# A decoder layer on eight cores: projections and output of neighbouring token groups placed between attention steps, rope scores of head pairs on row halves

## The chip, the cores and the metric

One Trainium2 chip, all 8 cores, each with 4 of the 32 sequences and no exchange between cores. The metric is the device time in microseconds (us) of the slowest core. Engines of a core: PE (TensorE, matmuls), DVE (VectorE), ACT (ScalarE), POOL (GpSimd), SP (SyncE, here only DMA issues). Each engine works its own instruction list strictly in the order written and waits on semaphores. The profile gives TensorE's granted clock as a share: 1.00 is 2.4 GHz, 0.50 is 1.2 GHz.

## What is computed

For each sequence of 2048 tokens with 1024 channels:

```python
x_q, x_kv, k_rope_raw, gate_a, u_pool, gate_b = split(x @ w_in)      # 512, 256, 64, 512, 512, 512
q  = rms_norm(x_q) @ w_uq      # 4 heads x (128 nope + 64 rope)
kv = rms_norm(x_kv) @ w_ukv    # 4 heads x (128 k + 128 v)
p  = softmax(causal((q_nope . k_nope + rope(q_rope) . rope(k_rope)) * scale))
y_a = (p @ v) * silu(gate_a)
y_b = ((window_mean(u_pool) - u_pool) @ pool_w[group]) * pool_scale * silu(gate_b)   # windows 2, 4, 8, 16
out = layer_norm(alpha * x + concat(y_a, y_b) @ w_out) * ln_g + ln_b
```

## The kernel before

Weights lie in SBUF as bf16. Tokens go in groups of 512 (`TG`), four to a sequence (`tg` 0 to 3), sixteen to a core. The order of work is written out by hand; the helper `op` puts the semaphore waits that buffers require in front of each instruction. Per group, one after the other:

- Input projection (`inproj_chunk`, L357): 19 chunks of 128 output columns, 8 matmuls of 512 tokens each: u, gate a, gate b, x_q, x_kv, k_rope. ACT evicts from PSUM (Copy, Silu, Square); DVE makes the pooling windows (L380, L390). Sums of squares by matmuls with ones (L420, L425, L429).
- Queries (L486): per head two chunks of 4 matmuls, the second with rope columns and their rotation, so that one multiplication by a table (L493) makes 128 rows, and the score contracts 128 rows with a doubled key `kdup`. Keys and values (L498, L507, evicted by DVE at L501, L510), pooling weights (L517, L519).
- Attention, head by head, key block by key block: score matmuls nope (L559) and rope (L562), on a diagonal block a matmul that adds a mask (L566), exp by ACT (L568), and two steps later the value matmuls (L537), four of 129 columns for a full block. A full block has 512 queries, the four diagonal blocks of a head 512, 384, 256 and 128. Group `tg` has 4·tg full and 4 diagonal blocks per head.
- The next group's x is transposed by PE (`emit_xT`, L337, L340), then the attention output (L583, L585). Output projection (L595, 64 matmuls), residual and statistics (L599, L603, L606), three small ACT steps, then normalisation, gain and bias on DVE (L621, L624, L626), which run beside the next group's input projection. Stores are issued by SP.

POOL issues casting loads and computes nothing in the loop. PSUM has 8 banks, taken in rotation by `next_bank` from a list (`ringA` of five, `ringS` of four, `ringC` of eight).

Of the kernel before, what the change touches and what calls it, by code (L numbers as in the profile page):

```python
# [6 lines left out]
F32 = mybir.dt.float32  # L7
# [100 lines left out]
def build_nc(nseq=NSEQ):  # L108
    nc = bass.Bass("TRN2", target_bir_lowering=False)
# [18 lines left out]
    cst_mats = din("cst_mats", [128, 3, 128])  # L128
    out = nc.dram_tensor("out", [nseq, S, D], F32, kind="ExternalOutput").ap()

    with ExitStack() as es:
# [101 lines left out]
        xb_sem = [dsem(f"xbf{i}") for i in range(4)]

        def load_xbf(si, tg):
            for tt in range(4):
                t0 = tg * TG + tt * 128
                dma(POOL, xb_sem[tt], xbf[:, tt, :], x[si, t0:t0 + 128, :], writes=[bf(f"xbf{tt}")])

        load_xbf(0, 0)  # L240
        w_in_v = w_in.rearrange("(kc p) c -> p kc c", p=128)
        SEG = {}
        for (nm, dst, src, n) in (("kr", C_KR, 768, 64), ("u", C_U, 1344, 512), ("ga", C_GA, 832, 512), ("gb", C_GB, 1856, 512),
                                  ("xq", C_XQ, 0, 512), ("xkv", C_XKV, 512, 256)):
            dma(POOL, dsem("w_in_" + nm), w_in_bf[:, :, dst:dst + n], w_in_v[:, :, src:src + n], writes=[bf("w_in_" + nm)])
            for c in range(dst, dst + n, 128):
                SEG[c] = [bf("w_in_" + nm)]
        SEG[C_KR] = [bf("w_in_kr"), bf("w_in_rot")]

        d_st1, d_st2, d_st3 = dsem("stage1"), dsem("stage2"), dsem("stage3")  # L250
        stg_uq = Vaug_flat[:, 0:4 * 768 * 2].bitcast(F32).rearrange("p (k c) -> p k c", k=4)
        stg_ukv = Kn_flat[:, 0:2 * 1024 * 2].bitcast(F32).rearrange("p (k c) -> p k c", k=2)
        stg_pw = kdup[:, 0:1024].bitcast(F32).rearrange("p (g c) -> p g c", g=4)
        xr_sem = [dsem(f"xres{i}") for i in range(4)]
        pos_sem = dsem("pos")
        st_sem = [dsem(f"st{i}") for i in range(4)]

        state = {"bank": 0, "pt": 0}
# [6 lines left out]
        ringA = [0, 1, 5, 6, 7]  # L265
        ringC = [0, 1, 2, 3, 4, 5, 6, 7]
        ringS = [0, 1, 2, 3]

        XT_ALL = [bf(f"xT{tt}_{half}") for tt in range(4) for half in range(2)]

        def build_table(si, tg):
            tok0 = tg * TG
            dma(SP, pos_sem, posi[:], positions[si:si + 1, tok0:tok0 + TG].broadcast_to([128, TG]), writes=[bf("scrX")])
            op(DVE, lambda: nc.vector.tensor_copy(out=tabu[:], in_=posi[:]), reads=[bf("scrX")], writes=[bf("tabu")])
            op(DVE, lambda: nc.vector.tensor_scalar(out=tabu[:], in0=tabu[:], scalar1=cols[:, 0:1], scalar2=cols[:, 1:2],
                                                    op0=ALU.mult, op1=ALU.add),
               reads=[bf("tabu"), bf("consts")], writes=[bf("tabu")])
            op(DVE, lambda: nc.vector.tensor_copy(out=posi[:], in_=tabu[:]), reads=[bf("tabu")], writes=[bf("scrX")])
            op(DVE, lambda: nc.vector.tensor_copy(out=tabT[:], in_=posi[:]), reads=[bf("scrX")], writes=[bf("tabT")])
            op(DVE, lambda: nc.vector.tensor_tensor(out=tabu[:], in0=tabu[:], in1=tabT[:], op=ALU.subtract),  # L280
               reads=[bf("tabT"), bf("tabu")], writes=[bf("tabu")])
            op(DVE, lambda: nc.vector.scalar_tensor_tensor(out=tabu[:], in0=tabu[:], scalar=0.5, in1=tabu[:],
                                                           op0=ALU.is_gt, op1=ALU.subtract),
               reads=[bf("tabu")], writes=[bf("tabu")])

        def table_sin():
            op(ACT, lambda: nc.scalar.activation(out=tabT[:], in_=tabu[:], func=AF.Sin, scale=-6.2831845),
               reads=[bf("tabu")], writes=[bf("tabT")])

        def prep_weights():  # L290
            load_slow_consts()
            dma(SP, d_st1, stg_uq, w_uq.rearrange("(kc p) c -> p kc c", p=128), writes=[bf("Vstage")])
            dma(SP, d_st2, stg_ukv, w_ukv.rearrange("(kc p) c -> p kc c", p=128), writes=[bf("Kstage")])
            dma(SP, d_st3, stg_pw, pool_w.rearrange("g c d -> c g d"), writes=[bf("kdstage")])
            op(DVE, lambda: nc.vector.tensor_scalar(out=w_in_bf[:, :, C_ROT:C_ROT + 32], in0=w_in_bf[:, :, C_KR + 32:C_KR + 64],  # L295
                                                    scalar1=-1.0, scalar2=None, op0=ALU.mult),
               reads=[bf("w_in_kr")], writes=[bf("w_in_rot")])
            op(DVE, lambda: nc.vector.tensor_copy(out=w_in_bf[:, :, C_ROT + 32:C_ROT + 64], in_=w_in_bf[:, :, C_KR:C_KR + 32]),
               reads=[bf("w_in_kr")], writes=[bf("w_in_rot")])
# [384 lines left out]
```

How the kernel before makes its waits and increments, by code:

```python
def _wait_deps(E, reads, writes):  # L57
    deps = []
    for b in reads:
        if b.w is not None:
            deps.append(b.w)
    for b in writes:
        if b.w is not None:
            deps.append(b.w)
        deps.extend(b.r.values())
    for t in deps:
        if t.eng is E and E.is_pe:
            continue
        if E.seen.get(t.key, 0) >= t.val:
            continue
        E.h.wait_ge(t.sem, t.val)
        E.seen[t.key] = t.val
# [12 lines left out]
def op(E, fn, reads=(), writes=(), inc=True):  # L85
    _wait_deps(E, reads, writes)
    ins = fn()
    if inc:
        E.n += 1
        ins.then_inc(E.sem, 1)
        tok = Tok(E.sem, E.name, E.n, E)
    else:
# [15 lines left out]
def build_nc(nseq=NSEQ):  # L108
# [514 lines left out]
                       reads=[bf(f"xres{xs}"), bf(f"mvb{xs}"), bf(f"mvc{xs}")], writes=[bf(f"xres{xs}")])  # L623
                    op(DVE, lambda xs=xs: nc.vector.tensor_tensor(out=xres[:, xs, :], in0=xres[:, xs, :], in1=lng_bc[:], op=ALU.mult),
                       reads=[bf(f"xres{xs}"), bf("consts")], writes=[bf(f"xres{xs}")])
                    op(DVE, lambda xs=xs: nc.vector.tensor_tensor(out=xres[:, xs, :], in0=xres[:, xs, :], in1=lnb_bc[:], op=ALU.add),
                       reads=[bf(f"xres{xs}"), bf("consts")], writes=[bf(f"xres{xs}")])
                    dma(SP, st_sem[xs], out[si, t0:t0 + 128, :], xres[:, xs, :], reads=[bf(f"xres{xs}")])
        while tail_pending:
            tail_pending.pop(0)()
        for xs in range(4):
            nc.sync.wait_ge(st_sem[xs].sem, st_sem[xs].n)
    return nc
```

## Time and profile before

| | us |
|---|---|
| median of 3 runs | 1600.43 |
| the runs | 1595.66, 1600.43, 1720.3 |
| span of the profiled execution, slowest core | 1588.4 |
| spans of its 8 cores | 1580.6 to 1588.4 |
| PE, DVE, ACT, POOL busy | 1446.7, 1016.6, 735.9, 41.7 |

The span runs from the first to the last instruction; the runs' time has a little around it as well. Busy time of PE is the sum of modelled matmul durations that overlap, so the distance between the starts of neighbouring matmuls tells its rate.

### The profile page before, as it was taken

How to read it: one execution, taken by the hardware profiler on the slowest of the kernel's cores; microseconds unless marked ns; L12 is line 12 of the kernel's file. 1: busy time of each engine (PE TensorE's matmuls, PEld its weight loads, DVE VectorE, ACT ScalarE, POOL GpSimd, SP SyncE). 2: the span in 40 equal slices, each digit the busy share in tenths (PEclk: the TensorE clock that was granted, in tenths of full speed). 3: DMA queues.
4: the chain of work that ended last, by engine and by line, in shares of the span. 5: the costliest groups of instructions: out<-in, count | busy, mean ns of one | idle time of the engine just before them, and what ended most of it. 6: DMA issues, size and time to landing. Idle time of an engine off the chain costs nothing.

```text
span 1588.4 us, 27584 instructions; the slowest of 8 cores (1580.6 to 1588.4 us)
## 1 busy us (share of the span) xinstructions
PE 1446.7 (91%) x8992; PEld 737.5 (46%) x8992; DVE 1016.6 (64%) x1850; ACT 735.9 (46%) x1393; POOL 41.7 (3%) x81
## 2 busy tenths in 40 slices
PE   1959998999999989998998999999899899999994
PEld 1424453645544454453644445464454445445462
DVE  1288677385478767567177876738537876856717
ACT  0413543646552544543834354374565254454382
POOL 2000000000000000000000000000000000000000
PEclk9969999999999999999999999999999999999997
DMA  9923122120131312022022212213012121300201
GB/s 141 206 52 101 39 54 87 28 107 8 28 113 28 113 28 106 8 41 100 2 67 73 72 69 41 100 23 112 8 28 107 34 106 29 112 8 14 93 2 53
DMA packets 40747, 100.88 MB, mean 64 GB/s; under 512 B 6176, under 2 KB 11936, under 8 KB 40608
## 3 DMA queue, kind: packets, MB, share of 16 engines
q1 hardware_dynamic: 23968, 75.29, 13.2%
q0 software_dynamic: 16640, 23.83, 10.1%
q8 instruction: 76, 1.25, 0.3%
q14 instruction: 63, 0.52, 0.1%
HBM read 89.37 MB, written 33.55 MB: 77 GB/s over the span
## 4 chain that ended last, share of the span: by engine, by line
PE 73%; DVE 13%; issue 6%; DMA 4%; ACT 3%; DVEq 0%; SPq 0%; ACTq 0%
PE pb L360 28%; PE pb L595 13%; PE pb L537 9%; PE pb L559 7%; PE pb L562 7%; PE pb L486 4%; DVE Vaug L510 2%; DVE Kn L501 2%; DMA kdup<-pool_w 2%; DVE yT L519 2%; DVE qr L493 2%; DVE xT L340 1%; DVE qn L490 1%; PE pb L337 1%; DMA gq<-q_norm_g 1%
## 5 line engine op out<-in xcount | busy, mean ns | idle before, releaser
L360 PE MATMUL pb<-xT,w_in_bf 128*128 128x512 bf16 x2432 | 542.4, 380 | 1.0 <-DVE w_in_bf L295 1.0
L568 ACT ACTIVATE pT<-pb,smalls 128x512 bf16<-128x512 f32 (+3 forms) x640 | 372.2, 625 | 275.7 <-PE pb L562 175.8
L360 PEld LDWEIGHTS pb<-xT,w_in_bf 128*128 128x128 bf16 x2432 | 236.9, 98 | 284.1 <-issue 4.7
L559 PE MATMUL pb<-qn,Kn 128*128 128x512 bf16 (+3 forms) x640 | 230.8, 361 | 19.8 <-DVE yT L519 18.6
L537 PE MATMUL pb<-Vaug,pT 128*128 128x129 bf16 x2176 | 233.7, 223 | 11.3 <-DVE rs L545 2.7
L562 PE MATMUL pb<-qr,kdup 128*128 128x512 bf16 (+3 forms) x640 | 230.6, 360 | 0.0
L595 PE MATMUL pb<-w_out_bf,yT 128*128 128x512 bf16 x1024 | 223.6, 379 | 1.4 <-DVE yT L585 1.2
L537 PEld LDWEIGHTS pb<-Vaug,pT 128*128 128x128 bf16 x2176 | 160.6, 99 | 134.0 <-issue 49.1
L545 DVE RECIPROCAL rs<-pb 128x2 f32<-128x2 f32 x128 | 21.7, 170 | 272.5 <-PE pb L537 269.7
L595 PEld LDWEIGHTS pb<-w_out_bf,yT 128*128 128x128 bf16 x1024 | 99.0, 98 | 120.4 <-issue 2.6
L610 ACT ACTIVATE mv<-mv,smalls 128x1 f32<-128x1 f32 x64 | 19.0, 297 | 287.5 <-DVE mv L606 287.5
L486 PE MATMUL pb<-xq_bf,w_uq_bf 128*128 128x512 bf16 x512 | 116.3, 385 | 15.4 <-DVE scrX L456 14.3
L599 DVE SCALAR_TENSOR_TENSOR xres<-xres,pb 128x512 f32<-128x512 f32 x128 | 88.0, 687 | 29.8 <-PE pb L595 23.5
L603 DVE BATCH_NORM_STATS2 stats<-xres 128x6 f32<-128x512 f32 x128 | 88.8, 694 | 13.9 <-DVE xres L599 0.9
L486 PEld LDWEIGHTS pb<-xq_bf,w_uq_bf 128*128 128x128 bf16 x512 | 49.3, 99 | 74.9 <-issue 20.1
L624 DVE TENSOR_TENSOR xres<-xres,lng_bc 128x1024 f32<-128x1024 f32 x64 | 78.4, 1225 | 7.1 <-DVE xres L621 0.5
L626 DVE TENSOR_TENSOR xres<-xres,lnb_bc 128x1024 f32<-128x1024 f32 x64 | 78.4, 1225 | 6.7
L559 PEld LDWEIGHTS pb<-qn,Kn 128*128 128x128 bf16 x640 | 64.0, 100 | 35.9 <-issue 30.1
L337 PE MATMUL pb<-mats_bf,xbf 128*128 128x128 bf16 x512 | 40.5, 223 | 38.5 <-DVE xT L340 27.9
L380 DVE TENSOR_TENSOR pws<-pws 128x512 f32<-128x512 f32 (+1 forms) x96 | 66.9, 696 | 10.0
L456 DVE TENSOR_TENSOR scrX<-pb,tabT 128x512 f32<-128x512 f32 x16 | 11.1, 691 | 95.5 <-PE pb L360 95.5
L405 ACT ACTIVATE sgb<-pb 128x512 bf16<-128x512 f32 x64 | 38.3, 598 | 72.2 <-PE pb L360 72.2
(85 smaller groups left out, 1374.7 us busy)
## 6 DMA issues: line engine op xcount, KB each, us to landing
xres<-x SPq DMA_DIRECT2D x64, 512.0 KB, 5.9
out<-xres SPq DMA_DIRECT2D x64, 512.0 KB, 3.0
xbf<-x POOLq DMA_DIRECT2D x64, 256.0 KB, 6.0
w_in_bf<-w_in POOLq DMA_DIRECT2D x4, 1024.0 KB, 33.4
scrX<-positions SPq DMA_DIRECT2D x16, 256.0 KB, 3.3
w_out_bf<-w_out POOLq DMA_DIRECT2D x1, 2048.0 KB, 54.5
Vaug<-w_uq SPq DMA_DIRECT2D x1, 1536.0 KB, 17.3
Kn<-w_ukv SPq DMA_DIRECT2D x1, 1024.0 KB, 23.5
```

The source lines that it names most:

```text
L360: op(PE, lambda kc=kc, bi=bi: nc.tensor.matmul(banks[bi][:], lhsT=w_in_bf[:, kc, c0:c0 + 128], rhs=xT[:, kc, :], start=(kc == 0), stop=(kc ...
L380: op(DVE, lambda dst=dst, src=src, lo2=lo2, sh=sh, L=L: nc.vector.tensor_tensor(out=dst[:, lo2:L], in0=src[:, lo2:L], in1=src[:, lo2 - sh: ...
L486: op(PE, lambda kc=kc, bi=bi, h=h, c0=c0: nc.tensor.matmul(banks[bi][:], lhsT=w_uq_bf[:, kc, h, c0:c0 + 128], rhs=xq_bf[:, kc, :], start=( ...
L537: op(PE, lambda ql=ql, pb=pb, gcol=gcol: nc.tensor.matmul(banks[pb][:, gcol:gcol + 129], lhsT=pT[:, slot, ql * 128:(ql + 1) * 128], rhs=Va ...
L559: op(PE, lambda bi=bi, kb=kb, c0=c0, h=h: nc.tensor.matmul(banks[bi][:, c0:TG], lhsT=Kn[:, h, kb * 128:(kb + 1) * 128], rhs=qn[:, h, c0:TG ...
L562: op(PE, lambda bi=bi, kb=kb, c0=c0, h=h, j=j: nc.tensor.matmul(banks[bi][:, c0:TG], lhsT=kdup[:, kb * 128:(kb + 1) * 128], rhs=qr[:, h, c ...
L568: op(ACT, lambda bi=bi, slot=slot, c0=c0: nc.scalar.activation(out=pT[:, slot, c0:TG], in_=banks[bi][:, c0:TG], func=AF.Exp, bias=zero_col ...
L595: op(PE, lambda c=c, bi=bi, half=half, tt=tt: nc.tensor.matmul(banks[bi][:], lhsT=yT[:, c, tt * 128:(tt + 1) * 128], rhs=w_out_bf[:, c, ha ...
L599: op(DVE, lambda bi=bi, half=half, xs=xs: nc.vector.scalar_tensor_tensor(out=xres[:, xs, half * 512:(half + 1) * 512], in0=xres[:, xs, hal ...
L603: op(DVE, lambda half=half, xs=xs: nc.vector.bn_stats(out=stats[:, xs, half * 6:(half + 1) * 6], in_=xres[:, xs, half * 512:(half + 1) * 5 ...
L624: op(DVE, lambda xs=xs: nc.vector.tensor_tensor(out=xres[:, xs, :], in0=xres[:, xs, :], in1=lng_bc[:], op=ALU.mult), reads=[bf(f"xres{xs}" ...
L626: op(DVE, lambda xs=xs: nc.vector.tensor_tensor(out=xres[:, xs, :], in0=xres[:, xs, :], in1=lnb_bc[:], op=ALU.add), reads=[bf(f"xres{xs}") ...
```

## The change

One kernel text is replaced by another with the same tiling. The work of a group is cut in two phases, and new functions carry the pieces.

- `g_phase(i)`: gate b, k_rope, rope queries, nope queries, transposes of attention output i-1, loads of x rows for its residual, gate a.
- `merge(attn_steps(i), b_units(i))`: the attention of group i, and between its steps the units of `b_units`: u of group i, x_q and x_kv of i+1 with their sums, the rope table, the output projection of i-1, keys and values of i+1, the layer norm of i-1. `merge` spreads the units by the costs written in the code.
- Attention goes by head pairs. Per step two nope scores, then two rope scores that contract 64 rows each, one on rows 0 to 63 and one on rows 64 to 127. The mask is a POOL `affine_select` on the exponentials. Three PSUM banks for scores, three for values, two (`RING_B`) for units, five (`RING_G`) for `g_phase`.
- Rope queries: two chunks for all heads, then DVE multiplications by cosine and sine and eight sums of 32 partitions.
- `pool_w` is folded into the u columns of `w_in` once (`fold_u`); the window works on the product.
- x^T arrives from the host in a second layout, so PE transposes no x; weights arrive in partition order.
- Value eviction goes from DVE to ACT, normalisation from DVE to ACT, gain and bias from DVE to POOL.

```diff
-        ringA = [0, 1, 5, 6, 7]
-        ringC = [0, 1, 2, 3, 4, 5, 6, 7]
-        ringS = [0, 1, 2, 3]
+        RING_B = [6, 7]
+        RING_G = [6, 7, 0, 1, 2]
+        PVB = [3, 4, 5]
...
+        def unit_kr(i, ring):
...
+            bi = chunk(C_KR, i, ring)
+            tt(scr[0:64, 0, 0:TG], banks[bi][0:64, :], cs[0:64, 0, :], ALU.mult, [bbuf[bi], bf("cs0")], [SCR[0]])
+            tt(scr[0:64, 1, 0:TG], banks[bi][64:128, :], cs[64:128, 1, :], ALU.mult, [bbuf[bi], bf("cs1")], [SCR[1]])
+            tt(kdup[0:64, sl], scr[0:64, 0, 0:TG], scr[0:64, 1, 0:TG], ALU.add, [SCR[0], SCR[1]], [bf(f"kd{tg}")])
+            cp(kdup[64:128, sl], kdup[0:64, sl], [bf(f"kd{tg}")], [bf(f"kd{tg}")])
...
+        def unit_qrope(ring):
+            bis = []
+            for t in range(2):
+                bi = next_bank(ring)
+                bis.append(bi)
+                for kc in range(4):
+                    mm(bi, banks[bi][:], w_uqr_bf[:, kc, t, :], xq_bf[:, kc, :], kc == 0, kc == 3, XQ + [bf("w_uq")], kc == 3)
+            for t in range(2):
+                tt(cs[:, t, :], cs[:, t, :], rinvq[:], ALU.mult, [bf(f"cs{t}"), bf("rinvq")], [bf(f"cs{t}")])
+            a, b = bis
+            for k, (src, t) in enumerate(((a, 0), (b, 1), (a, 1), (b, 0))):
+                tt(scr[:, k, 0:TG], banks[src][:], cs[:, t, :], ALU.mult, [bbuf[src], bf(f"cs{t}")], [SCR[k]])
+            for h in range(4):
+                p, r = divmod(h, 2)
+                for t in range(2):
+                    tt(qr[64 * r + 32 * t:64 * r + 32 * t + 32, p, :], scr[32 * h:32 * h + 32, 2 * t, 0:TG], scr[32 * h:32 * h + 32, 2 * t + 1, 0:TG],
+                       ALU.subtract if t == 0 else ALU.add, [SCR[2 * t], SCR[2 * t + 1]], [bf(f"qr{p}")])
...
+        def ln_apply(i, t):
...
+            act(xres[:, t, :], xres[:, t, :], AF.Identity, [X, bf(f"rstd{t}"), bf(f"nmr{t}")], [X],
+                scale=rstd[:, t:t + 1], bias=nmr[:, t:t + 1])
+            tt(xres[:, t, :], xres[:, t, :], lng_bc[:], ALU.mult, [X, bf("lng")], [X], E=POOL)
+            tt(xres[:, t, :], xres[:, t, :], lnb_bc[:], ALU.add, [X, bf("lnb")], [X], E=POOL)
...
+            def step(p, kb):
...
+                for hh in range(2):
+                    h = 2 * p + hh
+                    mm(sb_[hh], banks[sb_[hh]][:, c0:TG], Kn[:, h, ksl], qn[:, h, c0:TG], True, False,
+                       [bf(f"K{kb // 4}_{h}"), bf(f"qn{h}")], False)
+                for hh in range(2):
+                    r = slice(64 * hh, 64 * hh + 64)
+                    mm(sb_[hh], banks[sb_[hh]][:, c0:TG], kdup[r, ksl], qr[r, p, c0:TG], False, True,
+                       [bf(f"kd{kb // 4}"), bf(f"qr{p}")], hh == 1)
+                for hh in range(2):
+                    P = bf(f"pT{slots[hh]}")
+                    act(pT[:, slots[hh], c0:TG], banks[sb_[hh]][:, c0:TG], AF.Exp, [bbuf[sb_[hh]]], [P], scale=SCALE)
+                    if j >= 0:
+                        ap = pT[:, slots[hh], c0:c0 + 128]
+                        op(POOL, lambda ap=ap: nc.gpsimd.affine_select(out=ap, in_=ap, pattern=[[1, 128]], compare_op=ALU.is_ge, fill=fill0,
+                                                                       base=0, channel_multiplier=-1), reads=[P], writes=[P])
...
+        def g_phase(i):
...
+            for c in range(4):
+                unit_gate(i, C_GB, sgb, "sgb", c, R)
+            unit_kr(i, R)
+            unit_qrope(R)
+            for h in range(4):
+                unit_qn(h, R)
+            if i > 0:
+                unit_oT(0, R)
+                unit_oT(1, R)
+                load_res(i - 1)
+            for c in range(4):
+                unit_gate(i, C_GA, sga, "sga", c, R)
...
+                    L.append((0.43, lambda h=h: unit_k(i + 1, h, R)))
+                    L.append((0.43, lambda h=h: unit_v(i + 1, h, R)))
+                    if i > 0:
+                        L.append((0.0, lambda h=h: ln_apply(i - 1, h)))
...
+        for i in range(NT):
+            g_phase(i)
+            merge(attn_steps(i), b_units(i))
```

The last three lines of units stand in a loop over h at the end of `b_units`. `merge` takes the next attention step or the next unit by the share of each list's cost already issued; a unit of cost 0 follows at once.

## Rows read from the trace of the kernel before

**Rows 1.** The page's first part: busy time of each engine and its share.
```profile
PE 1446.7 (91%) x8992; PEld 737.5 (46%) x8992; DVE 1016.6 (64%) x1850; ACT 735.9 (46%) x1393; POOL 41.7 (3%) x81
```

**Rows 2.** Stretches: start, groups from output projection to output projection, end; length, busy, PEclk, DMA.
```profile
0.00:36.18 36.18, 4.04 (x32) 3.12 (x33) 6.01 (x16) 0.00 (x0) 10.70 (x23) 1.00 0.99 142
36.18:122.76 86.58, 66.38 (x355) 31.45 (x356) 45.33 (x101) 27.28 (x50) 3.49 (x7) 0.86 0.65 126
...
968.90:1068.87 99.97, 95.78 (x610) 49.49 (x611) 62.91 (x114) 51.19 (x95) 2.12 (x4) 0.98 0.20 56
1068.87:1181.36 112.49, 107.33 (x708) 56.42 (x708) 63.02 (x115) 61.82 (x111) 2.12 (x4) 0.97 0.17 50
1181.36:1259.78 78.42, 72.78 (x420) 35.52 (x420) 63.25 (x118) 30.29 (x63) 2.12 (x4) 1.00 0.25 71
1259.78:1346.96 87.18, 83.81 (x515) 42.13 (x516) 62.84 (x114) 40.38 (x79) 2.09 (x4) 1.00 0.22 64
...
1554.77:1588.40 33.63, 13.98 (x67) 6.16 (x64) 26.09 (x39) 4.68 (x14) 0.00 (x0) 0.76 0.16 63
```

**Rows 3.** PE in order of time, from two places: start, length, line, form, count.
```profile
1009.46 0.38 PE L420 MATMUL pb<-sq_bf,mats_bf 128*128 128x512 bf16 x1
1009.67 1.89 PE L360 MATMUL pb<-xT,w_in_bf 128*128 128x512 bf16 x8
1011.40 0.38 PE L420 MATMUL pb<-sq_bf,mats_bf 128*128 128x512 bf16 x1
...
1175.19 0.22 PE L566 MATMUL pb<-mats_bf 128*128 128x128 bf16 x1
1175.25 0.39 PE L537 MATMUL pb<-Vaug,pT 128*128 128x129 bf16 x4
1175.48 0.27 PE L559 MATMUL pb<-qn,Kn 128*128 128x256 bf16 x1
```

**Rows 4.** Three short stretches of one group, around the start of its attention (columns as above).
```profile
1125.00:1130.00 5.00, 3.97 (x17) 1.26 (x14) 4.54 (x7) 0.00 (x0) 0.00 (x0) 1.00 0.00 0
1130.00:1135.00 5.00, 1.95 (x5) 0.58 (x6) 4.72 (x8) 0.09 (x1) 0.00 (x0) 0.72 0.01 2
1135.00:1140.00 5.00, 5.00 (x27) 2.72 (x26) 2.54 (x5) 3.42 (x6) 0.00 (x0) 0.60 0.00 0
```

**Rows 5.** Groups by line and form on DVE: busy us, mean ns, idle before.
```profile
L599 DVE SCALAR_TENSOR_TENSOR xres<-xres,pb 128x512 f32<-128x512 f32 x128 | 88.0, 687 | 29.8 <-PE pb L595 23.5 <-DVE stats L603 0.5
L624 DVE TENSOR_TENSOR xres<-xres,lng_bc 128x1024 f32<-128x1024 f32 x64 | 78.4, 1225 | 7.1 <-DVE xres L621 0.5
L490 DVE TENSOR_TENSOR qn<-pb,rinvq 128x512 bf16<-128x512 f32 x64 | 43.5, 680 | 0.8 <-PE pb L486 0.8
L459 DVE TENSOR_TENSOR kdup<-scrX,tabu 64x512 bf16<-64x512 f32 x16 | 10.9, 683 | 1.7
L461 DVE COPY kdup<-kdup 64x512 bf16<-64x512 bf16 x16 | 4.6, 288 | 1.7
```

**Rows 6.** Groups by line and form on ACT.
```profile
L568 ACT ACTIVATE pT<-pb,smalls 128x512 bf16<-128x512 f32 x448 | 293.7, 689 | 266.7 <-PE pb L562 175.8 <-PE pb L566 70.9 <-PE pb L537 16.0
L405 ACT ACTIVATE sgb<-pb 128x512 bf16<-128x512 f32 x64 | 38.3, 598 | 72.2 <-PE pb L360 72.2
L568 ACT ACTIVATE pT<-pb,smalls 128x128 bf16<-128x128 f32 x64 | 23.6, 369 | 5.5 <-PE pb L566 4.5
```

**Rows 7.** Groups by line and form on POOL.
```profile
L213 POOL MEMSET ubuf<- 128x64 f32 x1 | 0.2, 151 | 0.0
L109 POOL MEMSET const-float32-0.0<- 128x1 f32 x1 | 0.1, 98 | 0.5 <-issue 0.5
```

**Rows 8.** The one-column matmuls among PE's groups.
```profile
L429 PE MATMUL pb<-mats_bf,sq_bf 128*128 128x1 bf16 x128 | 7.7, 164 | 0.0
```

**Rows 9.** Two of PE's waits: us in total, times, longest us.
```profile
PE pb L517 <- DVE Vaug L510: 20.0, 48, 0.5
PE pb L559 <- DVE yT L519: 18.6, 13, 3.1
```

More of the change, by code:

```diff
@@ L630, in build_nc, with mm, act @@
-        while tail_pending:
-            tail_pending.pop(0)()
-        for xs in range(4):
-            nc.sync.wait_ge(st_sem[xs].sem, st_sem[xs].n)
+        def mm(bi, out_ap, lhsT, rhs, start, stop, reads, inc, **kw):
+            op(PE, lambda: nc.tensor.matmul(out_ap, lhsT=lhsT, rhs=rhs, start=start, stop=stop, **kw),
+               reads=reads, writes=[bbuf[bi]], inc=inc)
+        def act(out_ap, in_ap, func, reads, writes, **kw):
+            op(ACT, lambda: nc.scalar.activation(out=out_ap, in_=in_ap, func=func, **kw), reads=reads, writes=writes)
@@ new lines, in unit_xkv, with unit_ssq @@
+        def unit_xkv(i, c, ring):
+            bi = chunk(C_XKV + c * 128, i, ring)
+            act(xkv_bf[:, c, :], banks[bi][:], AF.Copy, [bbuf[bi]], [bf(f"xkv{c}")])
+            act(sq_bf[:, c, :], banks[bi][:], AF.Square, [bbuf[bi]], [bf(f"sq{c}")])
+        def unit_ssq(n, dst, name, ring):
+            bi = next_bank(ring)
+            for c in range(n):
+                mm(bi, banks[bi][:], ones, sq_bf[:, c, :], c == 0, c == n - 1, [bf(f"sq{c}"), bf("mats")], c == n - 1)
+            act(dst[:], banks[bi][:], AF.Ln, [bbuf[bi], bf("smalls")], [bf(name)], bias=eps_rms, scale=1.0 / (128 * n))
+            act(dst[:], dst[:], AF.Exp, [bf(name)], [bf(name)], scale=-0.5)
@@ new lines, in unit_col @@
+        def unit_col(ring):
+            bi = next_bank(ring)
+            for c in range(2):
+                for t in range(4):
+                    mm(bi, banks[bi][:, t:t + 1], sq_bf[:, c, t * 128:(t + 1) * 128], ones[:, 0:1], c == 0 and t == 0, c == 1,
+                       [bf(f"sq{c}"), bf("mats")], c == 1 and t == 3, skip_group_check=True)
+            act(rinvcol[:], banks[bi][:, 0:4], AF.Ln, [bbuf[bi], bf("smalls")], [bf("rinvcol")], bias=eps_rms, scale=1.0 / 256)
+            act(rinvcol[:], rinvcol[:], AF.Exp, [bf("rinvcol")], [bf("rinvcol")], scale=-0.5)
@@ new lines, in unit_oT @@
+        def unit_oT(half, ring):
+            bi = next_bank(ring)
+            pv = banks[bi][:].bitcast(BF16).rearrange("p (t a b) -> p t a b", t=2, a=4)
+            for t2 in range(2):
+                t = half * 2 + t2
+                for h in range(4):
+                    op(PE, lambda t=t, t2=t2, h=h: nc.tensor.transpose(out=pv[:, t2, h, :], in_=po[:, t, h * 128:(h + 1) * 128], identity=ident),
+                       reads=[bf(f"po{t}"), bf("mats")], writes=[bbuf[bi]], inc=(t2 == 1 and h == 3))
+            sl = slice(half * 256, half * 256 + 256)
+            tt(yTa[:, :, sl].rearrange("p a (t b) -> p t a b", t=2), pv, sga[:, :, sl].rearrange("p a (t b) -> p t a b", t=2), ALU.mult,
+               [bbuf[bi]] + [bf(f"sga{c}") for c in range(4)], [bf(f"yTa{half}")])
@@ L634, in build_nc @@
+        for t in range(4):
+            nc.sync.wait_ge(d_st[t].sem, d_st[t].n)
     return nc
```

811 lines of the change are left out of this document (392 added, 419 removed).

## The prediction

> **What bounds the kernel now.** I read the busy times first: PE has 91% of the span, DVE 64%, ACT 46%, and POOL nearly nothing [rows 1]. Then the stretches by group. From one output projection to the next a group takes 78.4, 87.2, 100.0 and 112.5 us for tg 0 to 3, together 378, which I take for each of the four sequences [rows 2]. PE's order of time gives its rate at clock 1.00: one matmul of L420 and eight of L360 start 1.94 us before the next one, so a 512-column matmul costs 0.2157 us; four value matmuls cost 0.23, so a short one 0.056 to 0.058 [rows 3].
>
> With these I count a floor per group. Outside attention there are 274 matmuls of 512 columns (152 in, 32 queries, 16 keys and values, 6 sums, 4 pooling, 64 out), 48 transposes and 0.2 us of small ones. In attention a diagonal set of four heads has score columns for 20 such matmuls, 16 masks, and 40 value matmuls; a full block costs two scores and four values, 0.66 us, and there are 16·tg. That is 69.5 us for tg 0 and 10.5 more for each tg: 341 us a sequence. So 37 us of 378 are stalls and low clock. The waits show where: PE waits for DVE's value eviction and pooling product before attention [rows 9]. One such stretch shows what a thin stretch does to the clock: PE is busy 1.95 of 5 us, the clock is 0.72 in it and 0.60 in the next 5 us, where PE is full again [rows 4]. That is 2.0 us lost in the full one (0.40 of 5), 3.4 with the other.
>
> PE is the bound. The change is worth the columns that it takes from PE, less the places where PE, which takes its list in order, waits for another engine.
>
> **Columns removed.** Per group: 8 query matmuls, 4 pooling, 32 transposes of x, 16 masks: 1.73 + 0.86 + 1.79 + 0.90 = 5.3 us. Rope scores: if the two halves run at the same time, half of their columns go: 5 of 10 diagonal equivalents (1.08 us) and 16·tg halves (1.73·tg). The floor becomes 63.1 + 8.8·tg, 305 us a sequence, 36 us less; 14.4 of that is the pairing, 57 us in the kernel.
>
> **Stall 1, inside `g_phase`.** DVE's list from the k_rope chunk on: 3 products and sums at 0.69 and a copy of 0.29 (2.5 with gaps of 0.1, 1.7 us over 16 times); 2 multiplications of cosine and sine by the norm, 4 products from PSUM, 8 sums on 32 partitions, each at the 0.68 to 0.69 that 512 elements cost on 128 and on 64 partitions alike [rows 5] (9.7); then the first nope query, 0.7. That is 13 us. PE after the k_rope chunk needs 1.7 for the rope queries, 3.5 for nope queries, 0.45 for the first transposes. The five banks go round: the fourth nope query takes the first rope bank, the second transpose block takes the bank of the first nope query, which DVE evicts after all the rope work. So PE stands some 2 us before the fourth query and 5.5 before that block, and gate a is queued behind it: 7.6 us a group, 114 for 15 groups. Group 0 is bounded by loads. At half clock afterwards I add the 2.0 us of the full stretch [rows 4]: 30.
>
> **Stall 2, at the end of attention.** `merge` puts the layer norm of i-1 among the last steps, from the written costs. In tg 3 POOL's list is: mask j0, gain and bias 0, mask j1, gain and bias 1, mask j2, gain and bias 2, mask j3. The value matmuls of j1 to j3, and all of the next `g_phase`, stand behind these on PE. In tg 2 the order is the same; in tg 1 two norms come between; in tg 0 none.
> POOL's prices are not in the trace. For gain or bias, 1024 elements, the low end is 1.23 us, DVE's own time for it [rows 5]. Two memsets on POOL give 0.84 ns an element and stream (151 less 98 over 63 [rows 7]); two reads and a write one after the other make 2.7 us, the two reads alone 1.8. I take 2.2, the middle of these, since they are POOL's own rows; 0.3 for a mask by the same count (0.1 to 0.4).
> The Trainium skill, "GPSIMD Engine Reference", section 3.1, says that a two-input elementwise operation on GpSimd takes about 1.96 times what it takes on VectorE. By that a gain would take 2.4 us and the sum below would be 12 us higher; no row here shows one.
> ACT comes before POOL: the statistics of the last output tile keep ACT waiting until DVE has them (2.0 us after the tile: four DVE steps and gaps), then Ln and Exp 0.5, two exps 1.4, a value eviction 0.6, the normalisation 1.0 (0.60 for 512 [rows 6] and 0.83 ns for each further element, from 689 less 369 over 384). So in tg 3 the first gain starts 5.9 us after the last output tile, and the last value matmuls 6 gains and 6 masks later, at 20.9, where PE alone would be done at 8: 12.9 lost. tg 2: 4.5 + 15 less 8, 11.5. tg 1: 4.3 + 4 gains + 4 masks less 7, 7.3. tg 0: value evictions and normalisations in turn on ACT, 1.6 a piece with two banks, 3.5. The last group has its norms earlier, 6. Over 3, 4, 4, 3 and 1 groups: 10.5 + 29 + 46 + 39 + 6 = 130. The clock after the 11 long ones: 2.0 to 3.4 each, 27.
>
> **The rest.** Sums of squares that wait for ACT, the table switch ahead of the first exp, two score steps in a row with three banks: 2.5 us a group, 37. This is an estimate; before the same kinds of wait are part of the 37. DVE gets lighter by gain, bias, normalisation, x^T and value eviction and heavier by rope and table, about 54 us a group against 63 [rows 2]; ACT gets some 70 in tg 3 against 62, both hidden under PE's 90 or more outside the two stalls. The x^T loads sit on POOL's queue ahead of the norms, and SP's loads of x rows behind the stores, each with over 20 us in hand: nothing. The fold of pool_w is 32 short matmuls under the load of weights.
>
> **Start and end.** The start is bound by loads: 142 GB/s at a DMA share of 0.99 [rows 2]. The next stretch has 126 at 0.65, 194 at a full share. Up to u some 14 MB must come, 72 to 99 us; I take 85, and 27 for what PE still has in group 0: u, the x_q and x_kv of group 1, keys, values and a small attention. So group 0 ends at 112. Before, its output projection starts at 122.8. The end: 14 us of output projection, POOL's four pairs of gain and bias after it, 30 in all, against 33.6 [rows 2].
>
> **Sum**, against the profiled span of 1588.4: start 112; floors of groups 1 to 15, 4 x 305 less 63 for group 0 and 15 for projections that no further group needs, 1142; stall 1, 114 + 30; stall 2, 130 + 27; rest 37; end 30. That is 1622. The pairing has no row: no matmul of 64 rows is in the trace. Below, all of it is gained; above, none, 57 us more. I take the middle, 28: 1650. The median of the runs lies 12 us above the profiled span, so 1662.
>
> **Rivals.**
> (a) Rope halves do not overlap, and a change between full and half array drains it. A one-column matmul takes 164 ns from start to end [rows 8], against 0.056 between starts of short ones. 320 steps with two changes each, 164 ns apiece, add 105 us to the floor with the pairing, 48 to that without gain. From 1634 (without the 28) that is 1739; the chance is real because each step of the change alternates.
> The Trainium skill, "TensorEngine Tiling (Array Packing)", section Key Properties, says both that tiles run in parallel and that a change of tiling mode drains the engine. No row here shows either.
> (b) POOL is as quick as DVE: 1.23 instead of 2.2, 58 gains on the path (4 x 4 + 6 x 4 + 6 x 3), 56 us less, and 22 less of low clock: 1584, no measurable change. Against it: POOL's rows per element.
> (c) Faster: the rope chain hides under PE. Then stall 1 goes, 144 us, and the time is 1518. It decides where DVE's 18 steps take 0.45 us on average instead of 0.68: then the wait is 3.3 us a group, and 1662 less 64 less the clock's 30 is 1568. For it: a copy of 64 partitions in bf16 takes 0.288 [rows 5]. Against it: the sums read f32, and the one on 64 partitions takes 0.683.
>
> **Chances.** About 2% is what a measurement of this kernel can tell from no change, 1568 and 1632 being the bounds. My forecast 0.42, (a) 0.16, (b) 0.20, (c) and its like 0.22. So faster 0.22, same 0.20, slower 0.58. The forecast's own range is 1632 to 1705 (without and with the pairing, 1634 and 1691, and 15 for the mask's price). The whole range goes from 1540, within (c), to 1745, above (a).
>
> **What would show it.** Stall 1: the second transpose block of each `g_phase` waits 4 to 6 us for the eviction of the first nope query, and the clock falls there. Stall 2: value matmuls wait for `affine_select`, up to 8 us at the end of tg 2 and 3 and not in tg 0; POOL's gain at 2.2. Pairing: starts of the two rope halves a few tens of ns apart, or 0.22. I am wrong if groups come out at 70, 79, 88 and 97 or less from phase to phase: then the waits were hidden, and PE's floor decides.

## The result and the profile after

| | before | after |
|---|---|---|
| median of the runs, us | 1598.05 (4) | 1837.72 (4) |
| fastest run, us | 1589.12 | 1815.12 |
| span of the profiled execution, us | 1588.4 | 1814.1 |
| PE busy, us | 1446.7 | 1427.7 |
| span less PE busy, us | 141.7 | 386.4 |
| lost to low clock while PE is busy, us | 22.3 | 100.6 |
| mean granted clock | 0.975 | 0.901 |

The changed kernel takes 1.139 times the time before (95% interval 1.134 to 1.145). Two of its four runs were disturbed, so the fastest, 1815, is the one to hold against the fastest of other kernels, and in spans the change costs 226 us. The forecast said slower, and 1650 for the span; it is 164 short and the time lies outside the range.

Busy time counts overlapping matmuls once, so the fifth row is PE's idle time. The sixth is worked out from the table of 2-us stretches: in each, PE's busy time by one less the granted clock. Three steps then account for the 226: PE stands idle 245 us longer, loses 78 us more to the clock, and its matmuls at full clock take 97 us less (1424 before, 1327 after).

The page of after, its first line and busy times, beside [rows 1].
```profile
span 1814.1 us, 24850 instructions; the slowest of 8 cores (1809.0 to 1814.1 us)
PE 1427.7 (79%) x8064; PEld 648.1 (36%) x8064; DVE 879.7 (48%) x1566; ACT 744.8 (41%) x1383; POOL 398.3 (22%) x417
```
No engine is busier than before but POOL, which has 22%, and ACT, by 9 us. So nothing is saturated: the time is in waits. They come from the table of PE's waits (who waits, line; released by; us in total, times, longest).
```profile
PE pb L274 <- POOL pT L549: 95.9, 30, 4.7
PE pb L411 <- DVE qn L282: 83.8, 15, 5.9
PE pb L274 <- DVE scr L282: 42.8, 16, 6.9
PE pb L274 <- DMA w_in_bf<-w_xkv: 32.8, 1, 32.8
PE pb L274 <- DVE rs L491: 22.9, 12, 3.2
PE pb L274 <- DVE Kn L282: 22.6, 22, 3.7
PE pb L274 <- ACT sq_bf L278: 19.9, 27, 1.1
PE pb L274 <- ACT pT L278: 15.1, 29, 3.4
```
The first is the masks (L549 is the `affine_select`), the next two are `g_phase` (L411 the transposes of attention output). The rows shown make 336 of the 386 us.

Both places can be seen in one stretch, PE in order of time (start, length, line, form, count, idle before and what ended it): the end of a tg 3 attention, then `g_phase`.
```profile
1345.59 0.58 PE L274 MATMUL pb<-Vaug,pT 128*128 128x129 bf16 x6 [1.55 <-POOL pT L549]
1350.86 0.62 PE L274 MATMUL pb<-Vaug,pT 128*128 128x129 bf16 x4 [4.70 <-POOL pT L549]
...
1356.15 0.51 PE L274 MATMUL pb<-Vaug,pT 128*128 128x129 bf16 x2 [3.81 <-POOL pT L549]
1356.52 10.79 PE L274 MATMUL pb<-xT,w_in_bf 128*128 128x512 bf16 x40
1367.14 1.89 PE L274 MATMUL pb<-xq_bf,w_uqr_bf 128*128 128x512 bf16 x8
...
1373.45 1.02 PE L274 MATMUL pb<-xq_bf,w_uqn_bf 128*128 128x512 bf16 x4 [1.83 <-DVE scr L282]
...
1380.80 1.01 PE L411 MATMUL pb<-mats_bf,po 128*128 128x128 bf16 x8 [5.88 <-DVE qn L282]
```
What POOL did meanwhile, same columns:
```profile
1345.64 2.35 POOL L282 TENSOR_TENSOR xres<-xres,lng_bc 128x1024 f32<-128x1024 f32 x1
1348.13 2.34 POOL L282 TENSOR_TENSOR xres<-xres,lnb_bc 128x1024 f32<-128x1024 f32 x1
1350.42 0.54 POOL L549 TENSOR_SCALAR_AFFINE_SELECT pT<-pT 128x128 bf16<-128x128 bf16 x2
```
A pair of masks of 0.54 us stands behind a gain and a bias that take 4.8 us together: PE's 4.70 us wait ends where the masks at 1350.42 do.

The stretches (length; PE, PEld, DVE, ACT, POOL busy; PEclk, DMA share, GB/s) show what the idle PE does to its clock.
```profile
1340.00:1350.00 10.00, 4.27 (x39) 2.38 (x38) 1.38 (x2) 5.24 (x11) 9.37 (x6) 0.85 0.13 52
1350.00:1360.00 10.00, 5.33 (x17) 2.02 (x18) 2.04 (x7) 4.34 (x6) 9.71 (x9) 0.50 0.26 105
1360.00:1370.00 10.00, 10.00 (x47) 4.44 (x46) 2.28 (x4) 2.39 (x4) 1.04 (x1) 0.97 0.72 230
1370.00:1380.00 10.00, 3.09 (x20) 1.39 (x18) 9.25 (x16) 0.00 (x0) 0.00 (x0) 0.88 0.08 34
```
PE is busy 4.27 of 10 us, and in the next 10 it has 0.50, that is 1.2 GHz. In the 10 after those PE is busy throughout and the clock is 0.97. The 40 matmuls from 1356.52 start 10.62 us before the next line; at 0.2157 each [rows 3] they would take 8.63, so 2.0 us are lost behind this stall.

### The profile page after: what moved, and what is told of

Same layout as the page of the kernel before. It is cut to its first block, busy times and chain, and to the rows that moved or that the text cites. A ratio compares the mean times of both kernels' runs of the same rounds, so it can differ in the third digit from the quotient of the medians.

```text
span 1814.1 us, 24850 instructions; the slowest of 8 cores (1809.0 to 1814.1 us)
## 1 busy us (share of the span) xinstructions
PE 1427.7 (79%) x8064; PEld 648.1 (36%) x8064; DVE 879.7 (48%) x1566; ACT 744.8 (41%) x1383; POOL 398.3 (22%) x417
## 4 chain that ended last, share of the span: by engine, by line
PE 62%; DVE 15%; issue 11%; ACT 5%; POOL 4%; DMA 2%; DVEq 0%; ACTq 0%; POOLq 0%
PE pb L274 61%; DVE qr L282 4%; POOL xres L282 3%; DMA w_in_bf<-w_kr 2%; DVE scr L282 2%; DVE cs L282 2%; ACT xres L278 1%; ACT sq_bf L278 1%; PE pb L411 1%; ACT pT L278 1%; DVE kdup L282 1%; DVE scr L296 1%; POOL pT L549 1%; DVE qn L282 1%; ACT Vaug L278 1%
## 5 line engine op out<-in xcount | busy, mean ns | idle before, releaser
L274 PE MATMUL pb<-xT,w_in_bf 128*128 128x512 bf16 x2432 | 604.3, 405 | 41.6 <-DMA w_in_bf<-w_xkv 32.8
L278 ACT ACTIVATE pT<-pb 128x512 bf16<-128x512 f32 (+3 forms) x640 | 306.3, 533 | 281.9 <-PE pb L274 279.8
L549 POOL TENSOR_SCALAR_AFFINE_SELECT pT<-pT 128x128 bf16<-128x128 bf16 x256 | 81.3, 330 | 1294.6 <-ACT pT L278 1292.8
L274 PE MATMUL pb<-Vaug,pT 128*128 128x129 bf16 x2176 | 190.6, 225 | 120.1 <-POOL pT L549 95.9
L282 POOL TENSOR_TENSOR xres<-xres,lng_bc 128x1024 f32<-128x1024 f32 x64 | 151.6, 2368 | 62.4 <-ACT xres L278 62.4
L282 POOL TENSOR_TENSOR xres<-xres,lnb_bc 128x1024 f32<-128x1024 f32 x64 | 151.1, 2360 | 9.2 <-POOL xres L282 0.2
L274 PE MATMUL pb<-w_out_bf,yTa 128*128 128x512 bf16 x512 | 138.1, 394 | 10.6 <-DVE yTa L282 8.3
L491 DVE RECIPROCAL rs<-pb 128x3 f32<-128x3 f32 (+1 forms) x96 | 16.2, 168 | 256.9 <-PE pb L274 256.9
L274 PE MATMUL pb<-w_out_bf,yTb 128*128 128x512 bf16 x512 | 138.9, 396 | 0.0
L274 PE MATMUL pb<-qr,kdup 64*128 64x512 bf16 (+3 forms) x640 | 115.7, 358 | 0.0
L274 PE MATMUL pb<-xq_bf,w_uqn_bf 128*128 128x512 bf16 x256 | 63.5, 393 | 42.8 <-DVE scr L282 42.8
L411 PE MATMUL pb<-mats_bf,po 128*128 128x128 bf16 x256 | 28.0, 277 | 84.9 <-DVE qn L282 83.8
L282 DVE TENSOR_TENSOR qr<-scr 32x512 bf16<-32x512 f32 x128 | 87.3, 682 | 10.9 <-DVE qr L282 0.5
```

The source lines that it names most:

```text
L274: op(PE, lambda: nc.tensor.matmul(out_ap, lhsT=lhsT, rhs=rhs, start=start, stop=stop, **kw), reads=reads, writes=[bbuf[bi]], inc=inc)
L278: op(ACT, lambda: nc.scalar.activation(out=out_ap, in_=in_ap, func=func, **kw), reads=reads, writes=writes)
L282: op(E, lambda: E.h.tensor_tensor(out=out_ap, in0=a, in1=b, op=alu), reads=reads, writes=writes)
L411: op(PE, lambda t=t, t2=t2, h=h: nc.tensor.transpose(out=pv[:, t2, h, :], in_=po[:, t, h * 128:(h + 1) * 128], identity=ident), reads=[bf( ...
L491: op(DVE, lambda: nc.vector.reciprocal(out=rs[:, r0:r0 + n], in_=v[:, :, 128]), reads=[bbuf[bi]], writes=[R])
L549: op(POOL, lambda ap=ap: nc.gpsimd.affine_select(out=ap, in_=ap, pattern=[[1, 128]], compare_op=ALU.is_ge, fill=fill0, base=0, channel_mul ...
```

## The experiments

Each undoes one part of the change, or moves it, in the kernel after. Times are of the fastest run. The expectations of runs 1, 3, 4 and 5 count from the median of after, 1838; their differences are to be held against its fastest run, 1815.

**1. Norm out of the attention.** The gains on POOL no longer stand ahead of masks, but behind gate b of a later `g_phase`.
```diff
                 unit_gate(i, C_GB, sgb, "sgb", c, R)
+            if i > 1:
+                for t in range(4):
+                    ln_apply(i - 2, t)
             unit_kr(i, R)
...
-                    if i > 0:
-                        L.append((0.0, lambda h=h: ln_apply(i - 1, h)))
```


> Only the place of the layer norm changes: gain and bias of group i-1 are issued behind gate b of the next phase instead of among the last attention steps. In the changed kernel PE waits 95.9 us in 30 waits for POOL's masks. If the queue place is the cause (my theory), these waits fall to some 5 us, about 25 us of low clock go with them, and POOL's norms now run beside the rope chain of every group, which costs some 2 us a group as it does in tg 0 of the changed kernel (a wait of 4.83 instead of 1.83 us for the fourth nope query): 1838 - 121 + 22, about 1740. If POOL's pace as such is the limit, the wait only moves to the stores and loads of x rows: about 1838.


Measured: 1852, ratio 1.166 (1.157 to 1.176), 37 us slower than after. Both expectations missed. PE's waits in this kernel:
```profile
PE pb L411 <- DVE qn L282: 155.4, 15, 10.7
PE pb L274 <- DVE scr L282: 126.5, 16, 9.0
PE pb L274 <- POOL pT L549: 0.3, 1, 0.3
```
The masks' wait is gone, as wanted (95.9 to 0.3), but the two waits in `g_phase` rose from 126.6 to 281.9. DVE's rows say why (line, operation, out<-in, count, then busy us and mean ns):
```profile
L282 DVE TENSOR_TENSOR qr<-scr 32x512 bf16<-32x512 f32 x128 | 171.7, 1341 | 10.9 <-DVE qr L282 0.5
L282 DVE TENSOR_TENSOR cs<-cs,rinvq 128x512 f32<-128x512 f32 x32 | 79.0, 2509 | 0.5
L296 DVE COPY kdup<-kdup 64x512 bf16<-64x512 bf16 x16 | 32.1, 2008 | 1.6
L282 DVE TENSOR_TENSOR scr<-pb,cs 128x512 f32<-128x512 f32 x64 | 39.8, 684 | 0.5
```
The second and third of them on after:
```profile
L282 DVE TENSOR_TENSOR cs<-cs,rinvq 128x512 f32<-128x512 f32 x32 | 25.0, 822 | 0.5
L296 DVE COPY kdup<-kdup 64x512 bf16<-64x512 bf16 x16 | 10.5, 655 | 1.6
```
With POOL's long operations beside them, DVE's operations on SBUF operands take on average two to three times as long as on after (the sums 0.682 there); those with an operand from PSUM (`pb`) keep the 0.68 to 0.69 of [rows 5]. On after the copy is at 0.655 too, against 0.288 in [rows 5]: in tg 0 some gains run on into `g_phase` there. That was my new theory; run 2 tests it.

The averages mix two prices: two of the 16 copies take 0.29 us and fourteen 2.25. One of the fourteen, and what POOL did beside it (start, length):
```profile
1252.16 2.61 POOL L282 TENSOR_TENSOR xres<-xres,lnb_bc 128x1024 f32<-128x1024 f32 x1
1252.67 2.25 DVE L296 COPY kdup<-kdup 64x512 bf16<-64x512 bf16 x1
```
The copy ends at 1254.92, 0.15 after POOL's bias: it is not slowed by a factor but lasts until POOL's operation is over.

**2. The same place, gain and bias left out** (its output lacks them), all else as in run 1.
```diff
-            tt(xres[:, t, :], xres[:, t, :], lng_bc[:], ALU.mult, [X, bf("lng")], [X], E=POOL)
-            tt(xres[:, t, :], xres[:, t, :], lnb_bc[:], ALU.add, [X, bf("lnb")], [X], E=POOL)
```


> The kernel with the later norm (e1_norm_later), with gain and bias left out altogether, so its output lacks them; ACT's normalisation and the stores stay. In e1_norm_later PE waits 126.5 us for the fourth nope query and 155.4 for the second transpose block, against 42.8 and 83.8 in the changed kernel, and DVE's sums of two SBUF operands take 1.34 us instead of 0.68. Theory: POOL's long operations take the port from DVE, so without them the waits are back at about 30 and 84, DVE's sums at 0.68, masks are not waited for, and the time is 1852 - 155 - 20 of low clock, about 1675 to 1690. Rival: the normalisation on ACT beside the rope chain, or the stores, made the chain late: about 1850, the DVE times as in e1_norm_later.


Measured: 1660, ratio 1.045 (1.041 to 1.050), 192 less than run 1. DVE's rows:
```profile
L282 DVE TENSOR_TENSOR qr<-scr 32x512 bf16<-32x512 f32 x128 | 87.2, 682 | 10.9 <-DVE qr L282 0.5
L282 DVE TENSOR_TENSOR cs<-cs,rinvq 128x512 f32<-128x512 f32 x32 | 20.7, 688 | 0.5
L296 DVE COPY kdup<-kdup 64x512 bf16<-64x512 bf16 x16 | 4.6, 288 | 1.7
```
Every duration is back, and ACT's normalisation and the stores are still there, so POOL's long operations were what held DVE up. The waits in `g_phase` are 88.5 + 29.7. The run also says about what the gains cost on after: with none of them, and the normalisation in the later place, it takes 155 us less.

**3. The rope chain earlier in `g_phase`.** k_rope, transposes and rope queries come first; gate b, which ACT evicts, gives DVE time before the nope queries need banks.
```diff
-            for c in range(4):
-                unit_gate(i, C_GB, sgb, "sgb", c, R)
             unit_kr(i, R)
-            unit_qrope(R)
-            for h in range(4):
-                unit_qn(h, R)
             if i > 0:
                 unit_oT(0, R)
                 unit_oT(1, R)
                 load_res(i - 1)
+            unit_qrope(R)
+            for c in range(4):
+                unit_gate(i, C_GB, sgb, "sgb", c, R)
+            for h in range(4):
+                unit_qn(h, R)
```


> Only the order within the first phase of a group changes: k_rope, transposes of the attention output, rope queries, then gate b, nope queries, gate a. In the changed kernel PE waits 42.8 us for the fourth nope query and 83.8 us for the second transpose block. If the bank behind DVE's chain is the cause (my theory), 1 to 2 us a group stay, and the low clock after it goes: 1838 - 100 - 25, about 1710. If DVE's chain is a limit wherever it stands, the wait turns up at the first score steps, which need the rope sums and the nope queries: about 1810.


Measured: 1676, ratio 1.056 (1.050 to 1.062), 139 less than after. PE's waits:
```profile
PE pb L274 <- POOL pT L549: 96.9, 30, 4.7
...
PE pb L274 <- DVE yTa L282: 25.2, 8, 9.1
...
PE pb L274 <- DVE scr L282: 6.2, 6, 1.4
```
Of the 126.6 us in `g_phase`, 8 are left (6.2, and 1.9 for `qn`), and 16 are new: gate b now waits in seven groups for the bank of the transposes, which DVE empties with `yTa` (25.2 in all, against 8.3 on after, the one wait at the end). The masks' wait is as it was. Idle time fell by 106 (386 to 280) and low clock by 31 (100.6 to 69.4): a wait that goes takes its clock along.

**4. The rope table behind the third x_q chunk** instead of behind the sums; nothing else.
```diff
+                    if c == 2:
+                        L.append((0.0, lambda: table(i + 1)))
...
-                L.append((0.0, lambda: table(i + 1)))
```


> Only the rope table of the next group moves, from behind the column sums to behind the third x_q chunk, so that DVE's six steps (some 5.6 us) no longer stand ahead of the eviction of the first head pair's values. The changed kernel has 22.9 us of PE waiting for that eviction. Theory: these go, with 10 to 15 us of low clock after them: about 1803. Rival: the table then delays the window sums and the u eviction behind them, and nothing is gained: 1838.


Measured: 1776, ratio 1.119 (1.112 to 1.125), 39 less. The wait `DVE rs L491` fell from 22.9 to 7.5. It is the first head pair's value banks: there are three, so the next pair's value matmuls need a bank that DVE empties only after the table. On after it looks so:
```profile
1309.32 0.98 PE L274 MATMUL pb<-Vaug,pT 128*128 128x129 bf16 x5 [2.77 <-DVE rs L491]
1310.10 1.91 PE L274 MATMUL pb<-w_out_bf,yTa 128*128 128x512 bf16 x4
```
The four matmuls of 512 columns behind it take 1.91, and 1.03 later at full clock.

**5. Rope scores on 128 rows.** `qr` has a tile for each head, the other 64 rows zero, so that every matmul is of one shape.
```diff
-                    r = slice(64 * hh, 64 * hh + 64)
-                    mm(sb_[hh], banks[sb_[hh]][:, c0:TG], kdup[r, ksl], qr[r, p, c0:TG], False, True,
+                    mm(sb_[hh], banks[sb_[hh]][:, c0:TG], kdup[:, ksl], qr[:, 2 * p + hh, c0:TG], False, True,
```


> Rope scores contract all 128 rows again, the other half of the query tile being zero, so no matmul of 64 rows is left and no change between full and half array. By the order of time in the changed kernel a full step takes 1.31 us, two nope starts to rope 0.53, two rope halves 0.32, eight values 0.47; without halves it would be 4 x 0.2157 + 0.455, 1.32. Theory: the pairing gives nothing because each change of the array costs about 0.1 us: 1838 within 12. If the pairing gains its columns as the floor in the prediction has it, this kernel is 57 us slower: about 1895. If the changes cost more than they give, it is faster.


Measured: 1808, ratio 1.138 (1.132 to 1.145), 7 less. One step on after, PE in order of time:
```profile
1284.37 0.59 PE L274 MATMUL pb<-qn,Kn 128*128 128x512 bf16 x2
1284.89 0.39 PE L274 MATMUL pb<-qr,kdup 64*128 64x512 bf16 x2
1285.21 0.63 PE L274 MATMUL pb<-Vaug,pT 128*128 128x129 bf16 x8
1285.68 0.38 PE L274 MATMUL pb<-qn,Kn 128*128 128x512 bf16 x1
```
and in this run:
```profile
1281.74 0.59 PE L275 MATMUL pb<-qn,Kn 128*128 128x512 bf16 x2
1282.17 0.59 PE L275 MATMUL pb<-qr,kdup 128*128 128x512 bf16 x2
1282.60 0.62 PE L275 MATMUL pb<-Vaug,pT 128*128 128x129 bf16 x8
1283.06 0.38 PE L275 MATMUL pb<-qn,Kn 128*128 128x512 bf16 x1
```
From start to start: two nope scores 0.52, two halves 0.32, eight values 0.47, in all 1.31; with full rows 0.43, 0.43, 0.46, in all 1.32. The halves do overlap: in all 224 pairs of 512 columns in the trace of after the second starts 2 to 5 ns behind the first. But 0.1 us is added at each change of shape, twice a step, and that eats the 0.216 won. By the medians of the starts, the step from a full matmul to the halves takes 312 ns instead of 216, the one back 319; with 128 columns it is 151 and 159 instead of 56. So the price, 95 and 103 ns, does not depend on the columns, and the short blocks of the diagonal lose by the pairing: against the starts in this run 14 ns are won on each of 224 pairs and 41 to 146 lost on each of 96, together some 6 us, near the 7 measured.

**6. Gain and bias on DVE, same place** (E=POOL removed in both lines).


> Changed kernel with gain and bias on DVE instead of POOL, at the same place in the order. POOL then has only the masks. Theory: POOL's list, and the port that it shares with DVE, cost the 96 us of waits for masks and some 15 us of low clock; DVE needs 1.23 a step instead of 2.36, but key and value evictions stand behind it: 1815 - 96 - 15 + 25, about 1730. Rival: ACT's normalisations were the real limit at the end of attention, and DVE waits for them: about 1800.


Measured: 1766, ratio 1.111 (1.108 to 1.114), 50 less. The masks' wait is down to 10.7 us, but others grew:
```profile
PE pb L274 <- DVE Kn L282: 58.4, 35, 3.7
PE pb L274 <- DVE rs L491: 37.2, 15, 3.6
```
Key evictions and value evictions now queue behind the gains on DVE (22.6 to 58.4 and 22.9 to 37.2). So the place hurts on either engine.

**7. Runs 3, 4 and 5 together.**


> The three edits that shortened the changed kernel by themselves, together: rope work first in the first phase, table early, rope scores on all 128 rows; the norm stays on POOL among the last attention steps. The fastest runs alone were 1815.1 for the changed kernel, 1676.2, 1776.2 and 1807.7 for the three. If the waits are in different places and add up (my theory): 1815 - 139 - 39 - 7, 1630. If part of one is only uncovered by another: 1650 to 1670.


Measured: 1642, ratio 1.036 (1.031 to 1.041). The single gains, 139 + 39 + 7, would give 1630: nearly additive. PE still waits 98.4 us for masks behind POOL's gains, more than the 53 that are left above 1589; runs 8 and 9 take these out.

**8. As 7, gain and bias on DVE at the old place.**


> The three edits together, and gain and bias on DVE at their old place among the last attention steps. By the sum of the single effects: 1630 less what moving gain and bias to DVE gives in the changed kernel, 1630 - 85 = 1545; the difference to the kernel with the late norm shows what DVE's place in the order costs.


Measured: 1603, ratio 1.009 (1.007 to 1.012); 39 less than run 7, 58 more than expected. PE still waits for POOL 16.6 us, and 58.3 for `Kn`, in 35 waits as in run 6.

**9. As 8, and the norms behind the nope queries of the next phase,** ahead of gate a, where DVE has little to do (`load_res` behind them).


> The three edits together, and the norm on ACT and DVE behind the nope queries of the next phase, where nothing of the rope chain stands behind it. Theory: no mask waits for a norm, no DVE step shares a port with POOL's long ones: 1630 - 96 - 25 = 1509, plus up to 15 for tg 0, where DVE's 10 us of gain and bias run into the window sums: 1510 to 1525. Rival: the window sums and the u evictions behind them become the wait in every group: 1600.


Measured: 1500, ratio 0.944 (0.942 to 0.947): faster than both kernels. The page's first line and busy times:
```profile
span 1500.0 us, 24869 instructions; the slowest of 8 cores (1492.9 to 1500.0 us)
PE 1333.3 (89%) x8064; PEld 669.8 (45%) x8064; DVE 1001.8 (67%) x1695; ACT 749.3 (50%) x1383; POOL 105.6 (7%) x289
```
PE does the same 8064 matmuls as on after, 94 us faster by its busy time; the idle time is 167 us, low clock costs 14. The later place of the norms (ACT's part moves with them), run 8 to run 9, is worth 103 us.

**10. As 9, gain and bias on POOL.**


> The late-norm kernel (e7_three_dve_late) with gain and bias on POOL, at the same late place, behind no mask. Theory: masks come 20 us or more later and wait for nothing, but POOL's 19 us of norms a group now run beside the window sums and the k and u work, whose steps of two SBUF operands become 1.5 to 2 times as long: 1520 to 1560. Rival: DVE is relieved of 10 us a group and the kernel gets faster: 1485.


Measured: 1594, ratio 1.004 (1.003 to 1.006), 94 more than run 9, more than expected. No mask stands behind the gains here; DVE is held up beside them, as in run 1:
```profile
L283 DVE TENSOR_TENSOR qr<-scr 32x512 bf16<-32x512 f32 x128 | 164.2, 1283 | 10.5
```
PE's wait for `qn` is 80.2 us in this run and 3.8 in run 9.

**11. As 9, with the paired row halves.**


> The late-norm kernel on DVE (e7_three_dve_late, fastest 1500.0) with the rope scores of head pairs on row halves again. There PE is the bound in most of the span, so the pairing shows undisturbed. Theory: a change between full and half array costs about 0.1 us, two a step, as much as the pairing saves on full blocks and more on the short diagonal ones: 1500 to 1510. Rival by the prediction's floor: 57 us faster, 1443.


Measured: 1506, ratio 0.949 (0.946 to 0.952), 6 us slower than run 9. With few waits left the pairing is worth nothing either, so no wait had hidden its gain.

## Why the prediction had the sign and missed the size

The waits behind POOL and in `g_phase` came where they were forecast: with their low clock 301 us were counted, and runs 2 and 3 give 294. What failed are other terms of the sum: the pairing, counted as half won (28 us lost), won nothing (64 lost); the wait for value banks had no term (39 with its clock); the rest was taken at 37, and the small waits make 108; start and end were taken 33 too short.

**Columns removed.** Right within 16. 87 us were counted without the pairing; with full rows (run 5) PE's time at full clock is 1321 (1413 busy, 92 lost to low clock), 103 less than before. With the pairing it is 97 less, where 144 were counted.

**Stall 1.** Right in place and price: the fourth nope query waits 1.83 (2 forecast), the second transpose block 5.88 (5.5). In total 126.6 against 114. 1.8 of that is in group 0, whose phase I had left under the loads; most of the other 11 is in the three groups where POOL's gains run on beside the chain (up to 6.89 for the fourth query, where 1.83 is the rule). Run 3 takes the stall out, at the price of 16 us before gate b. It gave 139, against 144 for stall and clock. Rival (c), a chain hidden under PE, falls: the sums on 32 partitions take the 0.68 that I took from [rows 5].

**Stall 2.** Right in mechanism and prices, too large: 95.9 against 130. The rows by line and form:
```profile
L282 POOL TENSOR_TENSOR xres<-xres,lng_bc 128x1024 f32<-128x1024 f32 x64 | 151.6, 2368 | 62.4 <-ACT xres L278 62.4
L549 POOL TENSOR_SCALAR_AFFINE_SELECT pT<-pT 128x128 bf16<-128x128 bf16 x256 | 81.3, 330 | 1294.6 <-ACT pT L278 1292.8 <-issue 0.2
```
A gain takes 2.37 us (2.2 taken), a mask 0.33 (0.3). Rival (b), POOL as quick as DVE, falls with that. The Trainium skill, "GPSIMD Engine Reference", section 3.1, has a two-input operation take 1.96 times as long as on VectorE; the gain's 2.368 against the 1.225 of [rows 5] is 1.93, so the trace agrees. In the tg 3 shown, the waits sum to 10.1 where 12.9 were forecast. Without the gains (run 2) 155 us are gone, near the 157 that the stall and its clock were given. That this sum is near is luck: the masks' wait is 34 less than forecast, its clock 12 more (39 against 27), and 8 us of the waits in `g_phase` go with the gains too, as they hold up DVE's rope chain where they run on, which I had not seen.

**Clock.** Too small: 57 us were forecast, for the two stalls alone, and the loss is 101 (22 on before). The price of a stall is the smaller part of the error. Without stall 1 the loss is 31 less (run 3; 30 forecast), without the gains 39 less (run 2; 27 forecast), and in the stretch shown the clock is back at 0.97 between the two and the first has cost the 2.0 us of [rows 4]. Another 14 go with the wait for the value banks (run 4). The other 17 had no term either: the sum let PE run at full clock outside the two stalls.

**Pairing.** Half of 57 us was counted lost, 28; all of it was lost and 7 more (run 5). (By its own terms, 1.08 and 1.73·tg, the 57 is 59.) Rival (a) had the right mechanism for half of it: the changes do cost, about 0.1 us and not 0.164, but the halves overlap. 320 steps with two changes of 0.1 make 64, more than the columns won. The Trainium skill, "TensorEngine Tiling (Array Packing)", section Key Properties, states both sides, tiles that run in parallel and a drain at each change of mode; the two steps of run 5 agree with both. This step is 36 us off.

**Waits not counted.** The value bank behind the table (23 us, 39 with its clock by run 4) was no part of my sum: I looked for late banks in `g_phase` only, and did not follow which of the three value banks DVE empties after the table. In "the rest", 37 us, belong PE's waits for keys, sums of squares and exponentials, 57.6 in the rows shown, and about 50 in smaller rows.

**Start and end.** Group 0 was to end at 112; the next `g_phase` begins at 131.8. Its first matmul comes at 32.8, and stall 1 is in group 0 too (1.8 and 4.6 us). The end is 43.5 us against 30: 8.3 of it is one wait, as DVE is still at its window sums.

**Sum of the misses,** against the 164: pairing 36, value banks with their clock 39, start 20, end 13, the two stalls with theirs minus 7; that is 101. The other 63 no run took apart. The small waits are 71 above the 37 of "the rest" and the clock without a term is 17; against them the columns gave 16 more than counted. That is 72, some of it counted in start and end as well.

## What to carry to other kernels

Work moved to an idle engine is hidden only if nothing that PE needs soon stands behind it in that engine's list, and if it does not hold up the other engines: the same norm costs 103 us by its place with gain and bias on DVE (runs 8, 9), and gain and bias 94 by their engine (runs 9, 10). When a change interleaves stages, follow every PSUM bank to the instruction that empties it and list what stands ahead of that one on its engine. Count a thin stretch twice, once for its idle time and once for the clock after it.

## What the runs showed of the hardware

**DVE waits for POOL's long operations.** Beside POOL's gain and bias on 128x1024 f32, DVE's operations on two SBUF operands, and its copies, last until POOL's operation is over. In run 1, 28 of 32 multiplications of 128x512 took 2.71 to 2.83 us and the others 0.68 to 0.69; 42 of 128 sums of 32x512 2.29 to 2.81 and the others 0.67 to 0.69; 14 of 16 bf16 copies 2.25 and the others 0.29; a copy of 16 columns, 0.17 elsewhere, took 2.32 once. A product with one operand from PSUM stayed at 0.684 (runs 1 and 2). POOL's own operations have a median of 2.60 us there, 2.35 on after. The Trainium skill, "Advanced Engine Details and Errata", section GPSIMD Details, says that the Pool engine shares a read and a write interface with DVE and conflicts with its instructions that run in a 2-port mode or have two SBUF inputs; the rows agree, and put a price on it: some 2 us more for most of these operations on DVE, up to the length of POOL's own and whatever the length of DVE's.

**A pair of 64-row matmuls between full ones gains nothing.** Two start 2 to 5 ns apart and overlap, but each change of shape adds 0.1 us to the step (95 and 103 ns, with 128 columns as with 512, run 5).
